# Layer 0's first stage reordered: x in one queue ahead of the weights, five norms in a row, the first query unit around pair 1's modulations

## The chip, the cores and the metric

One core of one Trainium2 chip runs the whole program. The metric is the device time of one execution in microseconds (us). The kernel before took 1410.67 us (median of 3 runs, 1410.13 to 1411.56).

## The reference

One inference step of a two-layer backbone, in fp32. Five tiles of 128 tokens are computed: tile 0 is the context, tiles 1 to 4 are the latents. Only the beginning of layer 0 is touched by the change:

```python
def ada_modulation(cvec, w_mod, b_mod):
    m = (jax.nn.silu(cvec) @ w_mod + b_mod)[..., None, :]
    shift, scale, gate = jnp.split(m, 3, axis=-1)
    return shift, scale, gate
...
    shift, scale, gate = ada_modulation(c, lw['w_mod'], lw['b_mod'])
    h = layer_norm(x) * (1 + scale) + shift
    br = split_projection(h @ lw['w_in'])
    qa = apply_rope(rms_norm(br['qa'], lw['q_norm']), cos, sin)
```

`x` is 640 x 1024, `w_mod` 1024 x 3072, `w_in` 1024 x 3584. Behind this come two attentions, a gated MLP, their projections, a merge and a layer norm; then the second layer does the same.

## The kernel before, in words

**Engines and order.** A list of events, `ORDER`, is written out by `first_stages`, `layer_order` and `attention`. Each engine walks the whole list and issues its own part of each event, so the order of events is the order on every engine. Semaphores join the engines. An event that comes early in the list and waits holds up all that follows it on its engine.

**The first stage.** `ln` is the statistics of the five token tiles on VectorE (line 1392 and line 1394), then a root and a shift on GpSimd (lines 1764 to 1769). `nx` is the normalised tile on ScalarE (line 1185). `ht` turns a tile on TensorE (eight transposes, line 1017) and copies it out of PSUM, on ScalarE for the tiles in `XT_ON_ACT` (line 1234) and on VectorE for the others (line 1491). `mod` is a product of the conditioning with 256 columns of the modulation weights, in two halves of 512 KB of weights each (line 956); ScalarE copies the row out (line 1193), and `col` turns it into columns (TensorE line 964, VectorE line 1540). Blocks p and 4 + p are pair p: the shifts and scales of the channel tiles 2p and 2p + 1. `h` makes one channel tile of the modulated input: ScalarE writes the rounded part `h_hi` (line 1201), VectorE the exact value `hf` (lines 1567 and 1569) and the remainder `h_lo` (line 1573).

**The weights.** SyncE loads units of 128 x 1024 weights into raw buffers in the order in which the program uses them (line 861); eight buffers serve until the modulations of layer 0 are in, then three. `split` turns a raw unit into a rounded part `w_hi` on ScalarE (line 1137) and a remainder `w_lo` on GpSimd (line 1780); four such pairs form a ring. `mm` is a unit's product for all five token tiles, three matmuls of 512 columns for each of two channel tiles (lines 887 to 889). The four units 0 to 3 of the queries `q_a` need the channel tiles of pair 0 to 3. Splits 0 to 3 are placed by hand; from then on `with_splits` puts split n into the list as soon as the unit in its ring place has been used and split 3 has been placed.

**After the first stage.** `table` makes rotary tables on VectorE (lines 1499 to 1503). `in` is what happens to a finished query tile: its squares on ScalarE (line 1251), their sum on VectorE (line 1448), the root on GpSimd (line 1765), the rotation on VectorE straight from PSUM (lines 1402 to 1405, the third of which frees the tile's PSUM bank), the scaling (line 1462). The next weights on TensorE are those of the gate `gT 0` (line 939).

**PSUM.** `bank_plan` walks the list once and gives each stage a bank out of eight, or an even pair, by which has been free longest; TensorE waits for the former holder of each bank to be drained.

**Queues.** In the kernel before, ScalarE's queue carries the constants (304 columns), x tile 0, `setup` (identity and masks, 512 columns), x tiles 2 and 4; SyncE's carries x tiles 1 and 3 and then all the weights.

Of the kernel before, what the change touches and what calls it, by code (L numbers as in the profile page):

```python
# [7 lines left out]
P = 128  # L8
# [41 lines left out]
XT_ON_ACT = (0, 4)  # L50
# [134 lines left out]
def first_stages(out):  # L185
# [193 lines left out]

def weight_units(order):  # L380
# [97 lines left out]
def bank_plan():  # L478
# [24 lines left out]
    for e in ORDER:  # L503
# [19 lines left out]
        elif kind == "cr" and e[3] == 0:  # L523
            take(e[2], 2, until=e[2])
        elif kind == "mm" and e[3] == 0:
            for t in range(T):
# [101 lines left out]
CONST_SIZE = 2 * P + 2 * KT_D + DEPTH * 2 * KT_D  # L628


def build(nc, a, outs):
    with ExitStack() as ctx:
# [22 lines left out]
        pick = consts[:, 0:2 * P].rearrange("p (s n) -> p s n", s=2)  # L655
        rope = sb("rope", [P, LAT, 2, HD])
        _c = 2 * P
# [98 lines left out]
        ln_b_loaded, keep_hi_made, kept = sem("ln_b_loaded"), sem("keep_hi_made"), sem("kept")  # L756
        state_out, final = sem("state_out"), sem("final")
# [83 lines left out]
        with nc.Block() as block:  # L841
            @block.sync
            def _(sp):
                for t in (1, 3):
# [32 lines left out]
            def _(pe):  # L877
# [29 lines left out]
                def unit_pass(e):  # L907
                    _, l, name, n = e
                    width = WIDTH[name]
                    nk = UNIT // width  # L910
                    u = USERS[e]
                    pe.wait_ge(w_ready, u + 1)
# [3 lines left out]
                    for t in range(T):  # L916
# [6 lines left out]
                    if not ends:  # L923
                        did(last, w_used)
# [21 lines left out]
                for e in ORDER:  # L946
# [12 lines left out]
                    elif kind == "col":  # L959
# [3 lines left out]
                        for n in range(2):  # L963
                            last = pe.matmul(ps[:, s, 2 * n:2 * n + 2], mod_row[:, buf, n * P:(n + 1) * P], pick[:, 1, 0:2],
                                             start=True, stop=True)
                        did(last, filled[s])
                    elif kind == "bc":
                        _, l, g = e
                        s = begin(e)
                        pe.wait_ge(mod_summed, 2 * GATE_MODS.index(("mod", l, 8 + g)) + 2)  # L970
                        for v in range(2):
                            last = pe.matmul(ps[:, s, v * COLS:(v + 1) * COLS], pick[:, 0, :], mod_row[:, v, :],
# [46 lines left out]
                    elif kind == "mm":  # L1019
                        unit_pass(e)  # L1020
# [91 lines left out]

# [833 lines left out]
```

## Time and profile before

| What | Value |
|---|---|
| Time, median of 3 (lowest to highest) | 1410.67 us (1410.13 to 1411.56) |
| Profiled execution, first to last instruction (its span) | 1406.3 us |
| Median less this span | 4.4 us |
| TensorE busy | 1353.3 us, 96% of the span |
| VectorE, ScalarE, GpSimd busy | 769.7, 623.7 and 693.0 us |
| Chain that ended last: TensorE's share | 86% |

The page gives the profiled execution's own time as its span; what lies around it is taken as the 4.4 us to the median. PE is TensorE's matmuls, PEld its weight loads, DVE is VectorE, ACT ScalarE, POOL GpSimd, SP SyncE; a q behind an engine's name is its queue of instructions or DMAs. The program is bound by TensorE: a piece of idle time on it, or work added to it, lengthens the execution, unless a later wait of TensorE shrinks by as much.

### The profile page before, as it was taken

The numbers are of one execution on the slowest core, as the hardware profiler recorded it, in microseconds if no ns is written. First come the engines' busy times: TensorE is split into PE (matmuls) and PEld (weight loads), VectorE is DVE, ScalarE is ACT, GpSimd is POOL, SyncE is SP. The second block draws the span as 40 slices with busy tenths as digits, with TensorE's granted clock in tenths as the row PEclk, the third lists the DMA queues.
The fourth block names the chain that finished last, engine by engine and source line by source line (L and its number), as shares of the span: only waits on it lengthen the run. The fifth ranks groups of instructions, "written<-read, shape, count | busy, mean of one in ns | idle before, by whom it ended". The sixth has DMA issues, their size and how long they took to land.

```text
span 1406.3 us, 22404 instructions
## 1 busy us (share of the span) xinstructions
PE 1353.3 (96%) x8624; PEld 1252.1 (89%) x8624; DVE 769.7 (55%) x1605; ACT 623.7 (44%) x1298; POOL 693.0 (49%) x500
## 2 busy tenths in 40 slices
PE   6998999999999999999999999999999999999997
PEld 4898989899888999999877988998989989999985
DVE  5756773263873511656694577722458715036557
ACT  4436876234764211213254478852367733222230
POOL 3455565334665354344663566642256554445453
PEclk9999999999999999999999999999999999999999
DMA  9312001122012244354321210012111042225321
GB/s 374 125 61 80 16 31 46 61 88 67 31 46 98 98 165 151 104 210 136 120 101 39 91 61 31 31 46 79 61 61 45 31 135 67 70 76 195 131 79 76
DMA packets 36762, 126.94 MB, mean 90 GB/s; under 512 B 5040, under 2 KB 5680, under 8 KB 36656
## 3 DMA queue, kind: packets, MB, share of 16 engines
q1 hardware_dynamic: 29952, 108.54, 22.5%
q10 hardware_dynamic: 6704, 16.97, 3.3%
q8 instruction: 69, 1.13, 0.3%
q14 instruction: 37, 0.30, 0.1%
HBM read 119.73 MB, written 5.77 MB: 89 GB/s over the span
## 4 chain that ended last, share of the span: by engine, by line
PE 86%; DVE 6%; POOL 3%; ACT 2%; issue 2%; DVEq 0%; POOLq 0%; ACTq 0%
PE ps L939 50%; PE ps L887 6%; PE ps L889 6%; PE ps L888 6%; PE ps L1082 4%; PE ps L1072 3%; PE ps L1074 2%; PE ps L1093 2%; PE ps L1094 2%; DVE x L1745 1%; PE ps L956 1%; POOL with_eps L1764 1%; POOL w_lo L1780 1%; POOL p_f_a L1806 1%; POOL rstd L1765 1%
## 5 line engine op out<-in xcount | busy, mean ns | idle before, releaser
L1780 POOL TENSOR_TENSOR w_lo<-raw,w_hi 128x1024 fp32r<-128x1024 f32 x148 | 361.9, 2452 | 265.3 <-ACT w_hi L1137 182.4
L939 PE MATMUL ps<-h_hi,w_hi 128*128 128x320 f32 x1280 | 295.7, 312 | 8.7 <-DVE g_c L1685 4.6
L939 PE MATMUL ps<-h_hi,w_lo 128*128 128x320 f32 x1280 | 292.0, 309 | 0.0
L939 PE MATMUL ps<-h_lo,w_hi 128*128 128x320 f32 x1280 | 291.5, 309 | 0.0
L939 PEld LDWEIGHTS ps<-h_hi,w_hi 128*128 128x128 f32 x1280 | 218.0, 188 | 25.4 <-DVE g_c L1685 6.0
L1137 ACT ACTIVATE w_hi<-raw 128x1024 fp32r<-128x1024 f32 x148 | 154.1, 1055 | 145.1 <-DMA raw<-in_weights 67.3
L939 PEld LDWEIGHTS ps<-h_hi,w_lo 128*128 128x128 f32 x1280 | 215.1, 188 | 1.8
L939 PEld LDWEIGHTS ps<-h_lo,w_hi 128*128 128x128 f32 x1280 | 215.2, 188 | 1.6
L887 PE MATMUL ps<-w_hi,h_hi 128*128 128x512 f32 (+1 forms) x360 | 129.3, 359 | 2.1 <-POOL w_lo L1780 2.0
L889 PE MATMUL ps<-w_hi,h_lo 128*128 128x512 f32 (+1 forms) x360 | 127.6, 354 | 0.0
L888 PE MATMUL ps<-w_lo,h_hi 128*128 128x512 f32 (+1 forms) x360 | 127.5, 354 | 0.0
L1826 POOL TENSOR_TENSOR merge<-merge,gy 128x640 f32<-128x640 f32 x32 | 53.2, 1664 | 139.9 <-DVE gy L1700 139.9
L1806 POOL TENSOR_TENSOR p_f_a<-p_f_a,inv 128x640 f32<-128x640 f32 (+1 forms) x68 | 84.2, 1241 | 68.1 <-DVE inv L1658 67.8
L1700 DVE TENSOR_TENSOR gy<-ps,sg 128x640 f32<-128x640 f32 x32 | 26.3, 821 | 151.6 <-PE ps L939 151.6
L1645 DVE TENSOR_REDUCE top<-ps 128x1 f32<-128x512 f32 (+1 forms) x128 | 84.0, 657 | 32.1 <-PE ps L1074 29.8
L1806 POOL TENSOR_TENSOR p_f_b<-p_f_b,inv 128x512 f32<-128x512 f32 (+1 forms) x68 | 67.0, 1001 | 68.3 <-DVE inv L1658 67.7
L1308 ACT ACTIVATE p_hi<-ps 128x512 fp32r<-128x512 f32 x144 | 85.5, 594 | 26.7 <-PE ps L1082 23.5
L1356 ACT ACTIVATE sg<-ps,pack 128x640 f32<-128x640 f32 x32 | 25.4, 794 | 158.3 <-PE ps L939 158.3
L939 PE MATMUL ps<-o_hi,w_hi 128*128 128x320 f32 x384 | 89.1, 313 | 1.9 <-DVE merge L1693 1.9
L939 PE MATMUL ps<-o_hi,w_lo 128*128 128x320 f32 x384 | 87.5, 309 | 0.0
L939 PE MATMUL ps<-o_lo,w_hi 128*128 128x320 f32 x384 | 87.5, 309 | 0.0
L1072 PE MATMUL ps<-k_hi,q_t 128*128 128x128 f32 (+2 forms) x224 | 81.1, 380 | 5.8 <-ACT p_f_b L1297 2.8
(182 smaller groups left out, 2615.5 us busy)
## 6 DMA issues: line engine op xcount, KB each, us to landing
raw<-in_weights SPq DMA_DIRECT2D x190, 512.0 KB, 3.3
raw_more<-in_weights SPq DMA_DIRECT2D x10, 512.0 KB, 10.5
x<-in_x_sample ACTq DMA_DIRECT2D x6, 512.0 KB, 9.8
x_mid<-x ACTq DMA_DIRECT2D x5, 512.0 KB, 2.6
x<-x_mid ACTq DMA_DIRECT2D x5, 512.0 KB, 6.0
y_sample<-x SPq DMA_DIRECT2D x3, 512.0 KB, 2.6
pack<-in_pack ACTq DMA_DIRECT2D x2, 528.0 KB, 6.2
x<-in_x_sample SPq DMA_DIRECT2D x2, 512.0 KB, 5.1
```

The source lines that it names most:

```text
L887: pe.matmul(out, st_hi, mv_hi, start=start, stop=False)
L888: pe.matmul(out, st_hi, mv_lo, start=False, stop=False)
L889: return pe.matmul(out, st_lo, mv_hi, start=False, stop=stop)
L939: last = pe.matmul(ps[:, s + half, 0:HALF], w[:, u % RING, cols], acts[:, k, half * HALF:(half + 1) * HALF], start=k == 0 and part == 0, s ...
L1072: pe.matmul(ps[:, s, col:col + width], q_t[:, head, t * P:(t + 1) * P], k_hi[:, kv, src], start=True, stop=False)
L1082: last = pe.transpose(ps[:, s, h * P:(h + 1) * P], p_part(br, g)[:, h, i * P:(i + 1) * P], ident)
L1137: did(act.activation(w_hi[:, n % RING, :], raw_tile(r), ACT.Copy), hi_made)
L1308: did(act.activation(p_hi[:, n % 3, :], ps[:, s, :], ACT.Copy), p_hi_made)
L1645: after(did(dve.tensor_reduce(best[:, h:h + 1], ps[:, s, 0:n * P], axis=AX.X, op=ALU.max)))
L1780: did(pool.tensor_tensor(w_lo[:, n % RING, :], raw_tile(r), w_hi[:, n % RING, :], ALU.subtract), w_ready)
L1806: did(pool.tensor_tensor(part, part, inv[:, c, heads].unsqueeze(2).to_broadcast(list(part.shape)), ALU.mult), over_sum)
L1826: did(pool.tensor_tensor(merge[:, j, :], merge[:, j, :], gy[:, j % 2, :], ALU.add), merged)
```

## The change

The events of the first stage come in another order. SyncE's queue carries x tiles 1 to 4 ahead of all weights, ScalarE's carries x tile 0 first. The constants lose their block of 128 x 128 ones (GpSimd now makes it with a memset of a tile `ones`), and `setup` comes in two loads: the identity at the beginning, the masks with the rotary table, behind a semaphore `masks_loaded`. Turned tile 0 is copied out of PSUM by VectorE now. The five `nx` come one after the other, each followed by the turn of the tile before it, and pair 0's modulations are set among the last of them. Query unit 0 is taken apart by token tiles (event `mp`): tiles 0 and 1, then pair 1's modulations, tile 2, pair 1's columns, tiles 3 and 4. Split p + 1 stands right behind `h` of pair p.

```diff
-XT_ON_ACT = (0, 4)
+XT_ON_ACT = (4,)
...
+    def tile(p, t):
+        return ("mp", 0, "q_a", p, t)
+
     turned = [(("nx", 0, t), ("ht", 0, t)) for t in ARRIVAL]
     (nx0, ht0), (nx1, ht1), (nx2, ht2), (nx3, ht3), (nx4, ht4) = turned
     other = KT_D // 2
-    out.extend([nx0, ("mod", 0, 0, 0), ("mod", 0, 0, 1), nx1, ht0, ht1, nx2, nx3, ("mod", 0, other, 0), ht2,
-                ("mod", 0, other, 1), nx4, ht3])
+    out.extend([nx0, nx1, ht0, nx2, ht1, nx3, ht2, nx4, ("mod", 0, 0, 0), ("mod", 0, 0, 1), ht3, ("mod", 0, other, 0),
+                ("mod", 0, other, 1), ht4])
     cols(0)
-    out.extend([("split", 0), ht4, ("h", 0, 0), ("h", 0, 1)])
-    mods(1)
+    out.append(("split", 0))
     for p in range(KT_D // 2):
-        if p:
-            out.extend(("h", 0, j) for j in (2 * p, 2 * p + 1))
-            out.append(("split", p))
+        out.extend(("h", 0, j) for j in (2 * p, 2 * p + 1))
+        if p + 1 < KT_D // 2:
+            out.append(("split", p + 1))
         if p == 1:
             out.append(("load", 0, "pack"))
-        if p + 1 < KT_D // 2:
-            if p:
-                mods(p + 1)
+        if p == 0:
+            out.extend(tile(p, t) for t in range(2))
+            mods(p + 1)
+            out.append(tile(p, 2))
+            cols(p + 1)
+            out.append(tile(p, 3))
+        elif p + 1 < KT_D // 2:
+            mods(p + 1)
             cols(p + 1)
         out.append(("mm", 0, "q_a", p))
...
+def unit_tiles(e):
+
+    return range(T - 1, T) if e[1:] == (0, "q_a", 0) else range(T)
...
-                for t in (1, 3):
+                for t in range(1, T):
                     sp.dma_start(x[:, t, :], x_source(t)).then_inc(x_in[t], 16)
...
+                load(x_in[0], x[:, 0, :], x_source(0))
                 load(const_loaded, consts[:, :], a["consts"])
-                load(x_in[0], x[:, 0, :], x_source(0))
-                load(setup_loaded, setup[:, :, :].rearrange("p s n -> p (s n)"), a["setup"])
-                for t in (2, 4):
-                    load(x_in[t], x[:, t, :], x_source(t))
+                load(setup_loaded, setup[:, 0, :], a["setup"][:, 0:P])
...
+                            load(masks_loaded, setup[:, 1:4, :].rearrange("p s n -> p (s n)"), a["setup"][:, P:4 * P])
                             load(rope_loaded, rope[:, :, :, :].rearrange("p t c d -> p (t c d)"), a["rope"])
...
+                            dve.wait_ge(masks_loaded, 16)
                             did(dve.tensor_copy(mask_r[:, :, :], setup[:, 1:4, :]), rounded)
...
+                did(pool.memset(ones[:, :], 1.0), zeroed)
```

How this stands on the engines, at three places. First ScalarE, from the copy of the last turned tile to the second `h` pair or second split. Before; `raw_more_67` is query unit 0, `gate_tanh` the modulation rows:

```order
L1137 ACTIVATE w_hi<-raw_more_67 128x1024
L1234 ACTIVATE xn_t<-ps 128x8x128
L1201 ACTIVATE h_hi<-xn_t,ada 128x128
L1201 ACTIVATE h_hi<-xn_t,ada 128x512
L1201 ACTIVATE h_hi<-xn_t,ada 128x128
L1201 ACTIVATE h_hi<-xn_t,ada 128x512
L1193 ACTIVATE gate_tanh<-ps 128x256 x2
```

Now, at the same place; `raw_more_68` is query unit 1:

```order
L1254 ACTIVATE xn_t<-ps 128x8x128
L1156 ACTIVATE w_hi<-raw_more_67 128x1024
L1221 ACTIVATE h_hi<-xn_t,ada 128x128
L1221 ACTIVATE h_hi<-xn_t,ada 128x512
L1221 ACTIVATE h_hi<-xn_t,ada 128x128
L1221 ACTIVATE h_hi<-xn_t,ada 128x512
L1156 ACTIVATE w_hi<-raw_more_68 128x1024
L1213 ACTIVATE gate_tanh<-ps 128x256 x2
```

Split 0 moved from ahead of the copy to behind it, and split 1 from behind `h` of pair 1 to behind `h` of pair 0.

Second TensorE, from the last turned tile to query unit 0. Before:

```order
L1017 MATMUL ps<-ident_r,xn 128x128 x8
L956 MATMUL ps<-raw_more_68,silu_c 32x256 x4
L956 MATMUL ps<-raw_more_69,silu_c 32x256 x4
L956 MATMUL ps<-raw_more_70,silu_c 32x256 x4
L956 MATMUL ps<-raw,silu_c 32x256 x4
L964 MATMUL ps<-const_tile,gate_tanh 128x2 x4
L887 MATMUL ps<-w_hi,h_hi 128x512
```

Now, from the end of token tile 1 to the start of token tile 3 of that unit (tiles 0 and 1 stand ahead of this, behind the columns of pair 0):

```order
L906 MATMUL ps<-w_hi,h_lo 128x512
L974 MATMUL ps<-raw_more_69,silu_c 32x256 x4
L974 MATMUL ps<-raw_more_70,silu_c 32x256 x4
L974 MATMUL ps<-raw,silu_c 32x256 x8
L904 MATMUL ps<-w_hi,h_hi 128x512
...
L906 MATMUL ps<-w_hi,h_lo 128x512
L982 MATMUL ps<-const_tile,gate_tanh 128x2 x4
L904 MATMUL ps<-w_hi,h_hi 128x512
```

The four halves of pair 1's modulations and its columns moved from ahead of the unit into it.

Third ScalarE around `h` of pair 3, at the end of the first stage. Before; `square` is the first query tile's:

```order
L1193 ACTIVATE gate_tanh<-ps 128x256 x2
L1201 ACTIVATE h_hi<-xn_t,ada 128x128
L1201 ACTIVATE h_hi<-xn_t,ada 128x512
L1201 ACTIVATE h_hi<-xn_t,ada 128x128
L1201 ACTIVATE h_hi<-xn_t,ada 128x512
L1137 ACTIVATE w_hi<-raw 128x1024 x4
L1251 ACTIVATE square<-ps 128x512 x2
```

Now:

```order
L1213 ACTIVATE gate_tanh<-ps 128x256 x2
L1156 ACTIVATE w_hi<-raw 128x1024 x2
L1221 ACTIVATE h_hi<-xn_t,ada 128x128
L1221 ACTIVATE h_hi<-xn_t,ada 128x512
L1221 ACTIVATE h_hi<-xn_t,ada 128x128
L1221 ACTIVATE h_hi<-xn_t,ada 128x512
L1156 ACTIVATE w_hi<-raw 128x1024
L1271 ACTIVATE square<-ps 128x512 x2
```

Since split 3 is placed earlier, `with_splits` puts splits 4 and 5 (gates 0 and 1) ahead of `h` of pair 3, which before stood ahead of splits 3 to 6. On GpSimd the seven remainders keep their order.

The bank plan comes out differently too. Gate 0 takes banks 2 and 3 in both kernels. Before, their last holders were the columns and the modulations of pair 3's second block; now bank 2 was last held by query tile 2, which VectorE drains in its rotation.

## Rows read from the trace of the kernel before

**Rows 1.** The page's busy times, share of the span, instructions.
```profile
PE 1353.3 (96%) x8624; PEld 1252.1 (89%) x8624; DVE 769.7 (55%) x1605; ACT 623.7 (44%) x1298; POOL 693.0 (49%) x500
```

**Rows 2.** Stretches: us, engines' busy time and instructions, clock, DMA share, GB/s.
```profile
9.00:26.20 17.20, 12.71 (x120) 8.55 (x121) 13.02 (x26) 12.34 (x16) 7.66 (x16) 1.00 1.03 411
26.20:36.30 10.10, 10.04 (x73) 7.61 (x73) 3.88 (x10) 4.02 (x7) 2.63 (x1) 1.00 0.96 372
```

**Rows 3.** Timeline, TensorE: start, duration, line, operation, count, idle before.
```profile
20.38 1.06 PE L1017 MATMUL ps<-ident_r,xn 128*128 128x128 f32 x8
25.32 1.02 PE L964 MATMUL ps<-const_tile,gate_tanh 128*128 128x2 f32 x8 [2.01 <-ACT gate_tanh L1193]
26.20 0.48 PE L887 MATMUL ps<-w_hi,h_hi 128*128 128x512 f32 x1
33.19 0.64 PE L956 MATMUL ps<-raw,silu_c 128*32 128x256 f32 x8
35.05 1.24 PE L964 MATMUL ps<-const_tile,gate_tanh 128*128 128x2 f32 x8
43.15 0.64 PE L956 MATMUL ps<-raw_more,silu_c 128*32 128x256 f32 x8
59.83 0.45 PE L939 MATMUL ps<-h_hi,w_hi 128*128 128x320 f32 x2
```

**Rows 4.** Timeline of the first stage, VectorE, ScalarE and GpSimd.
```profile
7.86 1.29 DVE L1392 BATCH_NORM_STATS2 bn<-x 128x6 f32<-128x512 f32 x2 [7.86 <-DMA x<-in_x_prompt]
10.86 1.24 ACT L1185 ACTIVATE xn<-x,nmr,rstd 128x1024 f32<-128x1024 f32 x1 [5.49 <-POOL nmr L1769]
20.14 1.05 ACT L1137 ACTIVATE w_hi<-raw_more 128x1024 fp32r<-128x1024 f32 x1
21.26 2.38 POOL L1780 TENSOR_TENSOR w_lo<-raw_more,w_hi 128x1024 fp32r<-128x1024 f32 x1 [3.22 <-ACT w_hi L1137]
21.48 1.02 ACT L1234 ACTIVATE xn_t<-ps 128x1024 f32<-128x1024 f32 x1 [0.30 <-PE ps L1017]
22.62 2.29 ACT L1201 ACTIVATE h_hi<-xn_t,ada 128x128 fp32r<-128x128 f32 x4
23.64 0.53 DVE L1569 TENSOR_SCALAR hf<-xn_t,ada 128x512 f32<-128x512 f32 x1
24.21 0.82 DVE L1573 TENSOR_TENSOR h_lo<-hf,h_hi 128x640 fp32r<-128x640 f32 x1
```

**Rows 5.** Single DMA issues (at 0.72, 1.17 and 44.1 us): count, KB, us to landing.
```profile
x<-in_x_sample SPq DMA_DIRECT2D x1, 512.0 KB, 4.1
x<-in_x_prompt ACTq DMA_DIRECT2D x1, 512.0 KB, 6.7
raw<-in_weights SPq DMA_DIRECT2D x1, 512.0 KB, 3.7
```

**Rows 6.** VectorE beside GpSimd: timeline; then durations min/median/max by line.
```profile
49.86 10.28 POOL L1780 TENSOR_TENSOR w_lo<-raw,w_hi 128x1024 fp32r<-128x1024 f32 x4 [7.33 <-ACT w_hi L1137]
52.66 2.42 DVE L1501 TENSOR_SCALAR pack<-pack 128x128 f32<-128x128 f32 x1
L1501 DVE TENSOR_SCALAR pack<-pack x2: 220/1318/2416, 52.7 to 671.1; 128x128 f32<-128x128 f32 x2
L1573 DVE TENSOR_TENSOR h_lo<-hf,h_hi x8: 824/826/827, 24.2 to 49.4; 128x640 fp32r<-128x640 f32 x8
L1719 DVE TENSOR_TENSOR m_lo<-merge,m_hi x16: 806/820/3014, 659.4 to 1349.2; 128x640 fp32r<-128x640 f32 x16
```

**Rows 7.** Timeline behind pair 3's columns, ScalarE and VectorE.
```profile
46.54 2.29 ACT L1201 ACTIVATE h_hi<-xn_t,ada 128x128 fp32r<-128x128 f32 x4 [1.01 <-DVE ada L1540]
60.73 0.69 DVE L1448 TENSOR_REDUCE ssq<-square 128x8 f32<-128x512 f32 x1
65.97 0.42 DVE L1405 TENSOR_TENSOR rot_s<-ps,table 128x256 f32<-128x256 f32 x1
```

**Rows 8.** Stretch at the program's end, columns as in rows 2.
```profile
1400.00:1402.00 2.00, 0.00 (x0) 0.00 (x0) 1.50 (x2) 0.00 (x0) 1.59 (x2) 0.61 0.00 0
```

More of the change, by code:

```diff
@@ L524, in bank_plan @@
             take(e[2], 2, until=e[2])
+        elif kind == "mp" and e[3] == 0:
+            stage = ("in", e[1], e[2], e[4])
+            take(stage, 1, until=stage)
         elif kind == "mm" and e[3] == 0:
-            for t in range(T):
+            for t in unit_tiles(e):
                 stage = ("out", e[1], 0, t) if e[2] == "out0" else ("in", e[1], e[2], t)
@@ L627 @@
 PACK_SIZE = _at
-CONST_SIZE = 2 * P + 2 * KT_D + DEPTH * 2 * KT_D
+CONST_SIZE = 2 + 2 * KT_D + DEPTH * 2 * KT_D
 def build(nc, a, outs):
@@ L654, in build @@
         ident = ident_r[:, :].bitcast(F32)
-        pick = consts[:, 0:2 * P].rearrange("p (s n) -> p s n", s=2)
+        pick = consts[:, 0:2]
+        ones = sb("ones", [P, P])
         rope = sb("rope", [P, LAT, 2, HD])
-        _c = 2 * P
+        _c = 2
         c_in = consts[:, _c:_c + 2 * KT_D].rearrange("p (s j) -> p s j", s=2)
@@ L756, in build @@
         ln_b_loaded, keep_hi_made, kept = sem("ln_b_loaded"), sem("keep_hi_made"), sem("kept")
+        masks_loaded = sem("masks_loaded")
         state_out, final = sem("state_out"), sem("final")
@@ L905, in in_ring, with unit_pass @@
                     return w_hi[:, u % RING, :], w_lo[:, u % RING, :]
-                def unit_pass(e):
-                    _, l, name, n = e
+                def unit_pass(e, tiles, closes):
+                    l, name, n = e[1:4]
                     width = WIDTH[name]
                     nk = UNIT // width
-                    u = USERS[e]
-                    pe.wait_ge(w_ready, u + 1)
+                    u = USERS[("mm", l, name, n)]
+                    if tiles[0] == 0:
+                        pe.wait_ge(w_ready, u + 1)
                     acts = (m_hi, m_lo) if name == "out0" else (h_hi, h_lo)
@@ L915, in unit_pass @@
                     ends = n == KT_D // nk - 1
-                    for t in range(T):
+                    for t in tiles:
                         stage = ("out", l, 0, t) if name == "out0" else ("in", l, name, t)
@@ L922, in unit_pass @@
                             did(last, filled[PLACE[stage][0]])
-                    if not ends:
+                    if closes and not ends:
                         did(last, w_used)
@@ L963, in _ @@
                         for n in range(2):
-                            last = pe.matmul(ps[:, s, 2 * n:2 * n + 2], mod_row[:, buf, n * P:(n + 1) * P], pick[:, 1, 0:2],
+                            last = pe.matmul(ps[:, s, 2 * n:2 * n + 2], mod_row[:, buf, n * P:(n + 1) * P], pick,
                                              start=True, stop=True)
@@ L969, in _ @@
                         s = begin(e)
+                        pe.wait_ge(zeroed, 3)
                         pe.wait_ge(mod_summed, 2 * GATE_MODS.index(("mod", l, 8 + g)) + 2)
                         for v in range(2):
-                            last = pe.matmul(ps[:, s, v * COLS:(v + 1) * COLS], pick[:, 0, :], mod_row[:, v, :],
+                            last = pe.matmul(ps[:, s, v * COLS:(v + 1) * COLS], ones[:, :], mod_row[:, v, :],
                                              start=True, stop=True)
@@ L1019, in _ @@
                     elif kind == "mm":
-                        unit_pass(e)
+                        unit_pass(e, unit_tiles(e), True)
+                    elif kind == "mp":
+                        unit_pass(e, range(e[4], e[4] + 1), False)
                     elif kind == "cr":
@@ L1908, in lay_out_small @@
     strips = np.arange(P)
-    pick = np.zeros((P, 2, P), np.float32)
-    pick[:, 0, :] = 1.0
+    pick = np.zeros((P, 2), np.float32)
     for v in range(2):
-        pick[strips % 32 == v, 1, v] = 1.0
+        pick[strips % 32 == v, v] = 1.0
     q_pos, k_pos = np.arange(P)[:, None], np.arange(P)[None, :]
```

## The prediction

> **What bounds the kernel.** I read the page's busy times first: TensorE is busy for 96% of the span [rows 1], so the question is only where it idles. Then the stretches of the beginning: from 9.0 to 26.2 us it is busy for 12.71 of 17.20 us, from 26.2 to 36.3 for 10.04 of 10.10 [rows 2]. So whatever the reordering gains must come out of the time ahead of 26.2 us, where query unit 0 starts, and whatever gap it opens behind that is paid in full. Then the timelines, engine by engine, for what releases what [rows 3, 4, 7], and the DMA issues and the durations of lines that run beside GpSimd [rows 5, 6].
>
> **Term 1: the norms and turns start earlier.** Before, x tile 0 landed at 7.86 [rows 4], 6.7 us after its issue behind the constants; x tile 1, first in its queue, took 4.1 from an issue at 0.72 [rows 5], so it was there at 4.8. Now tile 0 is first in its queue and shares the DMA engines with tile 1 alone. It lands between 4.8 and 7.3 (the issue at 0.72 plus 4.1 or 6.7, give or take); I take 5.6, near the first-in-queue row, a little later since two tiles of full size share. From landing to the first `nx` were 10.86 - 7.86 = 3.0 us, and `nx` takes 1.24 [rows 4], so turns start at 9.9. From there TensorE has five turns at 1.06, four modulation halves at 0.46 (33.19 to 35.05 is four) [rows 3], together 7.2, and I add 1.2 for its slower first turns: the last turn ends at 18.3, its copy (1.02) at 19.4. Call the end of that copy E. Before it was 21.48 + 1.02 = 22.50 [rows 4]. Gain so far 3.1 us. The other edits here cost nothing: the smaller constants and identity travel behind x, the memset of ones runs while GpSimd waits for the first statistics, the masks are loaded some 10 us before their use, and VectorE's extra copy of tile 0 falls between its last statistics and the last turn. If that cover failed, one copy is about 1.0.
>
> **Term 2: the first query unit.** Before, unit 0 with pair 1's modulations and columns ended at 33.19, which is 10.69 us behind E; the modulations ran in the wait for `h`, beside an idle of 2.01 [rows 3]. Now they are inside the unit and cost TensorE their full 1.86 + 1.0. What the unit waits for, counted from E: split 0 now stands behind the copy, so `w_hi` ends at E + 1.05 and `w_lo` (2.38) at E + 3.6 [rows 4]. The `h_hi` pairs (2.29 for both) end at E + 2.3 and E + 3.4, then split 1 follows at once, `w_hi` until E + 4.5.
>
> Whether GpSimd's remainder holds VectorE decides the rest. The row: beside four remainders from 49.86 a scaling of 128 x 128 took 2.42 us, and the same line took 0.22 in layer 1; an op of the same size and kind as `h_lo` reached 3.01 where its median is 0.82 [rows 6]. `h_lo` itself has never been longer than 0.827 [rows 6], but before none ran inside a remainder: split 0's ended ahead of the first `h_lo` at 24.21 [rows 4].
>
> The Trainium skill (SBUF — State Buffer, section "SBUF: two separate sides") says that an op of VectorE with two SBUF inputs and a GpSimd op take the shared port pair as an exclusive lock for the whole instruction. By that rule `h_lo` is held; by its own eight rows it would not be. The trace's m_lo row agrees with the rule: 3.01 us against 0.82.
>
> I go by the held rows. *Held:* `h_lo` of channel tile 0 waits for split 0's remainder, until E + 4.3; the next `hf` and `h_lo` meet split 1's remainder, which starts at about E + 4.5 and blocks until E + 6.9; `hf` (0.53) and `h_lo` (0.82) then end at E + 8.1. The second product of token tile 0 waits for that. A unit of five tiles and two channel tiles is 43.15 - (35.05 + 1.24) = 6.86, so 0.69 a product [rows 3]; nine are left, 6.2, with 2.9 of modulations and columns: unit 0 ends at E + 17.2 = 36.6, against 33.19: +3.4. *Not held:* `h_lo` of tile 1 ends at E + 4.9, the unit at E + 14.0 = 33.4: +0.2. So even then the 3.1 us gained are given back, because the modulations no longer fill a wait.
>
> **Between.** Pairs 2 and 3 keep their period, 43.15 - 33.19 = 9.96 [rows 3]: their `h` and splits are ready ahead of the unit, and the raw buffers that wait for splits 0 and 1 are refilled some 5 us ahead of use. Cost 0; were one refill late, up to 3.7 [rows 5].
>
> **Term 3: `h` of pair 3 behind splits 4 and 5.** Count from M, the start of pair 3's modulations (43.15 before). ScalarE must first do splits 4 and 5, whose raw buffers are freed by pair 3's own modulations at M + 0.5 and M + 0.9; a load takes 3.7 [rows 5], so they land at M + 4.2 and about M + 5.4. Splits 4 and 5 end at M + 5.4 and M + 6.5, the `h_hi` pairs at M + 7.6 and M + 8.8; before, they began at 46.54 = M + 3.4 [rows 7]. Unit 2 ends at M + 9.96, the second product of unit 3 wants `h_lo` of tile 7 at M + 10.65. *Not held:* it is there at M + 9.9, no cost. *Held:* the remainders of splits 4 and 5 run from M + 5.4 to about M + 10.9 with `h_lo` of tile 6 between them, then split 6's from M + 11.1, and `h_lo` of tile 7 ends behind that at M + 14.7: TensorE waits 4.1.
>
> **Term 4: gate 0 waits for query tile 2's bank.** Before, the first sum of squares began at 60.73 and the third rotation of the next tile ended at 65.97 + 0.42, that is 5.66 later [rows 7], and gate 0 had started at 59.83 = M + 16.7 [rows 3] without asking for it. Now it asks. *Not held in term 3:* the tables on VectorE end at about M + 14.0 (one of their ops meets split 6's remainder), bank 2 is free at M + 19.7, TensorE is there at M + 16.8: 2.9. *Held:* token tile 1 of unit 3 ends at M + 16.8, its squares 0.7 later, bank 2 is free at M + 23.1, TensorE is there at M + 20.9: 2.2. The lower bound of this term is 0, if the rotation came within the 2.8 us of token tiles 3 and 4.
>
> **Sum.** Held twice: 3.4 + 4.1 + 2.2 = 9.7, with M's 0.1 rounded in, 9.8. To this I add 0.8 for TensorE's clock: at the program's end, with nothing left for TensorE, the granted clock reads 0.61 in the stretch from 1400 to 1402 [rows 8], a mean of its two levels (1.2 and 2.4 GHz). Now TensorE does nothing from E to E + 4.3, little until E + 8.1, and waits 4.1 in term 3. A fall costs between 0 and about 2.5 each time. Total +10.6: the profiled execution 1406.3 to 1416.9, the median, 4.4 above it, 1421.3. Behind gate 0 both kernels have the same order, and the delay stays.
>
> **Rivals.**
> 1. *Held only once.* The first place alone: 3.4 + 2.9 = +6.3, 1417.0; the second alone: 0.2 + 6.3 = +6.5, 1417.2. For it: the second place hangs on the landing of two loads within a microsecond. Against: both times GpSimd has work queued when VectorE comes.
> 2. *Not held at all,* as `h_lo`'s eight rows would have it: 0.2 + 2.9 = +3.1, 1413.8. Against: the rows of lines 1501 and 1719.
> 3. *The earlier start carries through.* If x tile 0 lands at 4.8 and all turns take 1.06, E is 17.4; unheld, unit 0 ends at 31.4, 1.8 early, and if bank 2 comes free behind token tile 4 too, the end is at 1408.9; with a last 1 us from a sooner last turn, 1407.9. It decides from the point where `h_lo` of tile 1 is ready by E + 4.9 and gate 0 finds its bank drained. Against: gate 0's wait is in the order of the engines whatever x does.
> 4. *Worse:* the clock falls at both places and E is 1 us later: +14 or so, 1425.
>
> **Chances.** Held twice 0.55, held once 0.18, not held 0.14, rival 3 0.07, rival 4 0.06. The predicted time is 1421.3, the likeliest case alone spans 1418 to 1424. With 1413.5 to 1424.5 I leave out rival 3, rival 4 and the lower part of "not held". About 0.2% (2.8 us) is what a measurement of this kernel can tell from no change. Faster by more than that: 0.04, the best of rival 3; within it: 0.10, the rest of rival 3 and part of "not held"; slower 0.86.
>
> **What would show it.** Right: the copy of the last turned tile ends near 19.4; `h_lo` rows of 1.5 us and more beside GpSimd's first two remainders; an idle of TensorE of about 4 and then 3 us around the first product of unit 0; one of about 4 in unit 3 ahead of its second product; gate 0's first matmul waiting about 2 us for VectorE's rotation; pair 2's modulations at about 36.6 and gate 0 at about 70. Wrong: `h_lo` at 0.83 throughout, or gate 0 starting without a wait, or E later than 20.5, which would mean that x's landing was misjudged.

## The result

The changed kernel takes 1423.01 us (median of 4, 1419.68 to 1423.60) against 1411.12 (1410.13 to 1413.22) for the kernel before in the same rounds: a ratio of 1.0077, 95% interval 1.0064 to 1.0091. The forecast was 1421.3. The profiled execution has a span of 1421.7 us and took 1423.48, so 1.8 us lie around a span, not the 4.4 that the prediction took. With 1.8, the execution of before behind the rows took 1406.3 + 1.8 = 1408.1 (worked out, not timed), some 3 us under its kernel's median; the section on the prediction says what that did to the sum.

The first stage of the changed kernel comes first, all engines (start, duration, engine and line, operation, count, idle time before and what ended it). It answers to [rows 3] and [rows 4].

```profile
5.62 1.29 DVE L1412 BATCH_NORM_STATS2 bn<-x 128x6 f32<-128x512 f32 x2 [5.62 <-DMA x<-in_x_prompt]
9.99 5.26 PE L1036 MATMUL ps<-ident_r,xn 128*128 128x128 f32 x24 [9.99 <-ACT xn L1205]
18.22 1.09 PE L1036 MATMUL ps<-ident_r,xn 128*128 128x128 f32 x8
19.35 1.02 ACT L1254 ACTIVATE xn_t<-ps 128x1024 f32<-128x1024 f32 x1 [0.61 <-PE ps L1036]
20.27 1.05 ACT L1156 ACTIVATE w_hi<-raw_more 128x1024 fp32r<-128x1024 f32 x1
21.40 2.35 POOL L1802 TENSOR_TENSOR w_lo<-raw_more,w_hi 128x1024 fp32r<-128x1024 f32 x1 [6.80 <-ACT w_hi L1156]
22.50 1.93 DVE L1594 TENSOR_TENSOR h_lo<-hf,h_hi 128x640 fp32r<-128x640 f32 x1 [0.99 <-ACT h_hi L1221]
24.61 2.58 DVE L1590 TENSOR_SCALAR hf<-xn_t,ada 128x512 f32<-128x512 f32 x1
27.22 0.82 DVE L1594 TENSOR_TENSOR h_lo<-hf,h_hi 128x640 fp32r<-128x640 f32 x1
24.57 0.76 PE L904 MATMUL ps<-w_hi,h_hi 128*128 128x512 f32 x1 [4.47 <-DVE h_lo L1594]
28.10 0.80 PE L904 MATMUL ps<-w_hi,h_hi 128*128 128x512 f32 x1 [1.91 <-DVE h_lo L1594]
39.31 1.93 PE L974 MATMUL ps<-raw_more,silu_c 128*32 128x256 f32 x32
```

x tile 0 lands 2.2 us sooner, and the copy of the last turned tile ends at 20.37 instead of 22.50. From there the gain is lost: `h_lo`, 0.82 us without company, takes 1.93 beside split 0's remainder, and `hf`, 0.53 before, takes 2.58 beside split 1's. TensorE waits 4.47 and 1.91 us for them, and pair 2's modulations begin at 39.31 against 33.19.

Now the end of the first stage, ScalarE, GpSimd, VectorE, TensorE. Pair 3's modulations begin at 49.30 (43.15 before).

```profile
53.34 1.06 ACT L1156 ACTIVATE w_hi<-raw 128x1024 fp32r<-128x1024 f32 x1 [1.65 <-DMA raw<-in_weights]
54.63 1.06 ACT L1156 ACTIVATE w_hi<-raw 128x1024 fp32r<-128x1024 f32 x1 [0.23 <-DMA raw<-in_weights]
55.60 2.28 ACT L1221 ACTIVATE h_hi<-xn_t,ada 128x128 fp32r<-128x128 f32 x4
54.48 4.76 POOL L1802 TENSOR_TENSOR w_lo<-raw,w_hi 128x1024 fp32r<-128x1024 f32 x2 [5.82 <-ACT w_hi L1156]
60.59 2.35 POOL L1802 TENSOR_TENSOR w_lo<-raw,w_hi 128x1024 fp32r<-128x1024 f32 x1 [1.35 <-ACT w_hi L1156]
56.89 3.03 DVE L1594 TENSOR_TENSOR h_lo<-hf,h_hi 128x640 fp32r<-128x640 f32 x1 [3.23 <-ACT h_hi L1221]
60.67 2.95 DVE L1594 TENSOR_TENSOR h_lo<-hf,h_hi 128x640 fp32r<-128x640 f32 x1
60.06 0.47 PE L904 MATMUL ps<-w_hi,h_hi 128*128 128x512 f32 x1 [0.71 <-DVE h_lo L1594]
63.67 0.79 PE L904 MATMUL ps<-w_hi,h_hi 128*128 128x512 f32 x1 [2.68 <-DVE h_lo L1594]
73.88 0.42 DVE L1425 TENSOR_TENSOR rot_s<-ps,table 128x256 f32<-128x256 f32 x1
74.40 0.53 PE L957 MATMUL ps<-h_hi,w_hi 128*128 128x320 f32 x2 [1.54 <-issue]
82.47 0.56 PE L957 MATMUL ps<-h_hi,w_hi 128*128 128x320 f32 x2 [0.36 <-ACT g_t L1362]
```

Both `h_lo` of pair 3 are held by a remainder, TensorE waits 0.71 and 2.68 us in unit 3, and gate 0 starts 0.1 us after the rotation has left query tile 2's bank. The profile calls that wait of 1.54 "issue", since no semaphore event of its list ends there; the bank experiment below shows what it is. The row at 82.47 is gate 1's first matmul behind the turn of query tile 1, at 67.82 in the kernel before. It is the landmark that the experiments are read by, since the order behind it is the same in all kernels.

Third, the stretches around the two places (us, busy time and count of TensorE, its weight loads, VectorE, ScalarE, GpSimd; granted clock, DMA share, GB/s), beside 1.00 in [rows 2].

```profile
20.37:24.57 4.20, 0.00 (x0) 0.03 (x1) 2.87 (x4) 4.07 (x6) 2.40 (x2) 0.68 1.01 401
24.57:28.10 3.53, 1.62 (x4) 0.81 (x4) 3.44 (x3) 0.00 (x0) 2.33 (x1) 0.50 0.48 168
28.10:32.20 4.10, 4.10 (x9) 2.81 (x10) 0.00 (x0) 0.00 (x0) 0.00 (x0) 0.51 0.31 111
63.67:72.75 9.08, 9.08 (x27) 7.03 (x27) 5.38 (x11) 1.20 (x2) 1.92 (x2) 0.67 0.17 58
```

While TensorE waits, its clock falls to the lower level, 1.2 GHz, and stays there when work has come back. Nine matmuls behind the second wait take 4.10 us, 0.43 each from start to start where 0.23 is usual; in unit 3 the first fourteen take 6.07 (63.67 to 69.74). At 0.23 these would be about 2.3 and 3.3: 1.8 and 2.8 us that are no wait and yet lost.

### The profile page after: what moved, and what is told of

Same layout as the page of the kernel before. It is cut to its first block, busy times and chain, and to the rows that moved or that the text cites. A ratio compares the mean times of both kernels' runs of the same rounds, so it can differ in the third digit from the quotient of the medians.

```text
span 1421.7 us, 22406 instructions
## 1 busy us (share of the span) xinstructions
PE 1360.2 (96%) x8624; PEld 1257.1 (88%) x8624; DVE 769.5 (54%) x1606; ACT 623.5 (44%) x1297; POOL 692.9 (49%) x501
## 4 chain that ended last, share of the span: by engine, by line
PE 85%; DVE 6%; POOL 3%; ACT 2%; issue 2%; DMA 1%; DVEq 0%; POOLq 0%; ACTq 0%
PE ps L957 49%; PE ps L904 6%; PE ps L906 6%; PE ps L905 6%; PE ps L1103 4%; PE ps L1093 3%; PE ps L1095 2%; PE ps L1114 2%; PE ps L1115 2%; PE ps L974 1%; DVE x L1766 1%; POOL with_eps L1785 1%; POOL w_lo L1802 1%; POOL p_f_a L1828 1%; PE ps L1122 1%
## 5 line engine op out<-in xcount | busy, mean ns | idle before, releaser
L904 PEld LDWEIGHTS ps<-w_hi,h_hi 128*128 128x128 f32 x360 | 69.0, 192 | 24.4 <-POOL w_lo L1802 9.3
```

The lines of the kernel that those rows point to most:

```text
L904: pe.matmul(out, st_hi, mv_hi, start=start, stop=False)
```

## The experiments

All are timed against the kernel before on their own chip (median 1411.4 to 1412.5 us). The changed kernel itself is 1423.01, beside a median of 1411.12 of the kernel before. These medians differ by up to 1.4 us, so a difference of an experiment from 1423.01 carries an error of that size; where it matters, the difference of the ratios is given too.

**1. Split 1 late.** Split p + 1 stands behind `h` of pair p only for p = 1 and 2; split 1 goes behind pair 1's modulations.

```diff
-        if p + 1 < KT_D // 2:
+        if 0 < p < KT_D // 2 - 1:
             out.append(("split", p + 1))
...
             mods(p + 1)
+            out.append(("split", p + 1))
             out.append(tile(p, 2))
```

> The changed kernel with split 1 placed behind pair 1's modulations instead of right behind h of pair 0; all else as changed. Theory (GpSimd's remainder holds VectorE for a whole instruction): the first h_lo is still held by split 0 until about 24.4 us, but the second hf falls from 2.58 to 0.54 us and the second h_lo ends near 25.8 instead of 28.0; pair 2's modulations start near 37.1 instead of 39.31, the whole about 2 us below the changed kernel (about 1421). Rival (the unit is late because of the modulations inside it and TensorE's half clock, the hold is nothing): pair 2's modulations stay at 39.3, the time at 1423.

1420.13 us (1418.84 to 1421.38), ratio 1.0052 (1.0036 to 1.0069): 2.9 us less than the change, where the theory had 2. VectorE's `hf` and second `h_lo`, and the clock:

```profile
23.97 0.53 DVE L1591 TENSOR_SCALAR hf<-xn_t,ada 128x512 f32<-128x512 f32 x1
24.54 0.83 DVE L1595 TENSOR_TENSOR h_lo<-hf,h_hi 128x640 fp32r<-128x640 f32 x1
24.00:28.00 4.00, 4.00 (x11) 2.86 (x12) 1.33 (x3) 0.00 (x0) 0.00 (x0) 0.61 0.52 185
```

With nothing of split 1 on GpSimd, `hf` takes 0.53 again and TensorE has one wait, of 4.47, not two. Part of the fall of the clock stays.

**2. `h` of pair 3 first.** Splits 4 and on are put in only from `h` of pair 3 on, as in the kernel before.

```diff
-        started = started or e == ("split", RING - 1)
+        started = started or e == ("h", 0, KT_D - 1)
```

> The changed kernel with splits 4 and 5 behind h of pair 3 again; all else as changed. Theory: no h_lo of pair 3 is held, TensorE does not wait in unit 3 and keeps its full clock there, but gate 0 still waits for query tile 2's bank, some 3 us: gate 0 starts at about 69.4 (20 us behind pair 3's modulations) instead of 74.40, the time about 5 us lower, 1418. Rival (the bank alone makes gate 0 late): gate 0 stays at 74.4, since the wait for the bank only grows by what unit 3 gains, and the time stays at 1423.

1422.69 us (1421.59 to 1423.18), ratio 1.0072 (1.0057 to 1.0087): 0.3 less than the change (0.7 by the ratios), no clear difference, where the theory had some 5. The time is the rival's, but not its place for gate 0, which starts at 70.80. VectorE behind `h_lo` and TensorE at gate 0:

```profile
55.94 0.83 DVE L1594 TENSOR_TENSOR h_lo<-hf,h_hi 128x640 fp32r<-128x640 f32 x1
56.68 2.56 DVE L1520 CAST mask_r<-setup 128x384 fp32r<-128x384 f32 x1
70.80 0.87 PE L957 MATMUL ps<-h_hi,w_hi 128*128 128x320 f32 x2 [4.29 <-issue]
```

Unit 3 has no wait any more. But the masks (0.35 in the changed kernel) and the tables behind them meet the remainders now, so that the rotation that frees the bank ends only at 70.69, and gate 0 waits 4.29 us for it. There the clock falls (0.50 from 70.80 to 76), and gate 1 is at 81.56, 0.9 sooner. The wait had only changed its place.

**3. Another bank for gate 0.** Banks 3 and 4, which query tile 2 doesn't hold.

```diff
-            take(e[2], 2, until=e[2])
+            take(e[2], 2, 3 if e[2] == ("gT", 0, "a", 0) else None, until=e[2])
```

> The changed kernel with gate 0 put into banks 3 and 4, which nothing holds; all else as changed. Theory: gate 0 starts when unit 3 ends, at 72.75 instead of 74.40, 1.6 us less in all (1421.4). Rival (VectorE is late anyway and its next product is waited for instead): a wait of the same size at the first query transpose or at gate 1, and the time stays at 1423.

1417.26 us (four executions from 1416.08 to 1417.28, two at 1420.45 and 1422.49), ratio 1.0043 (1.0029 to 1.0057), where the theory had 1421.4. In the profiled one, VectorE's and GpSimd's rows for `h_lo` of tile 7 and split 6, and gate 0:

```profile
59.39 0.82 DVE L1594 TENSOR_TENSOR h_lo<-hf,h_hi 128x640 fp32r<-128x640 f32 x1
59.41 3.05 POOL L1802 TENSOR_TENSOR w_lo<-raw,w_hi 128x1024 fp32r<-128x1024 f32 x1 [1.45 <-ACT w_hi L1156]
66.52 0.45 PE L957 MATMUL ps<-h_hi,w_hi 128*128 128x320 f32 x2
```

Gate 0 has no wait, so the 1.54 of "issue" was the bank. The rest of the gain is a race: here `h_lo` starts 0.02 us ahead of split 6's remainder, takes its 0.82, and the remainder takes 3.05 instead of 2.35; in the changed kernel the remainder starts 0.08 us ahead (60.59 and 60.67) and `h_lo` takes 2.95. The edit touches nothing ahead of gate 0, so this race can fall either way in the changed kernel too: in the trace of experiment 8, which is edited at unit 0 only, this `h_lo` takes 0.83, and then gate 0 waits 3.25 for the bank. With the other bank the won race counts. That the two longer executions are those where the remainder wins is likely, but they have no trace.

**4. Remainders in pieces.** Splits 0 to 6 take their remainder in four instructions of 256 columns. The work is the same.

```diff
-                        did(pool.tensor_tensor(w_lo[:, n % RING, :], raw_tile(r), w_hi[:, n % RING, :], ALU.subtract),
-                            w_ready)
+                        for q in range(4 if n < 7 else 1):
+                            c = slice(q * COLS, (q + 1) * COLS) if n < 7 else slice(0, UNIT)
+                            last = pool.tensor_tensor(w_lo[:, n % RING, c], raw_tile(r)[:, c], w_hi[:, n % RING, c], ALU.subtract)
+                        did(last, w_ready)
```

> The changed kernel with the remainders of splits 0 to 6 made in four instructions of 256 columns instead of one of 1024; the same numbers. Theory (held for one whole instruction): each held instruction of VectorE waits for a piece of some 0.6 us instead of a remainder of 2.4: no h_lo or hf above 1.6 us, the second h_lo ends near 26 instead of 28.0, that of channel tile 7 near 60 instead of 63.6 where pair 3's modulations start at about 47.5, and the time is 5 to 8 us lower (about 1416.5). Rival (the two engines share bandwidth, or GpSimd's work as a whole comes first): the h_lo end where they did, and the time stays at 1423 or rises by the extra instructions.

1417.45 us (1416.83 to 1418.75), ratio 1.0038 (1.0023 to 1.0053): 5.6 less than the change (5.5 by the ratios).

```profile
23.02 0.99 DVE L1594 TENSOR_TENSOR h_lo<-hf,h_hi 128x640 fp32r<-128x640 f32 x1 [0.98 <-ACT h_hi L1221]
24.60 0.96 DVE L1590 TENSOR_SCALAR hf<-xn_t,ada 128x512 f32<-128x512 f32 x1
68.56 0.53 PE L957 MATMUL ps<-h_hi,w_hi 128*128 128x320 f32 x2 [3.10 <-issue]
```

VectorE's instructions wait for a quarter of a remainder only: 0.99 for 1.93, 0.96 for 2.58. A hold by the instruction is what makes this difference; a mere sharing of bandwidth would not depend on how the work is cut. The Trainium skill (SBUF — State Buffer, section "SBUF: two separate sides") calls the pair of ports that the two engines share a lock that is held for the whole instruction; the rows agree. Gate 0's wait for the bank has grown to 3.10, since TensorE comes sooner.

**5. `h` first and the other bank.** Edits 2 and 3 together.

> The changed kernel with both edits of the second and third experiment: h of pair 3 ahead of splits 4 and 5, and gate 0 in banks 3 and 4, which query tile 2 doesn't hold. Each alone measured 1422.69 and 1417.26. Theory (the second experiment's gain was given back by the wait for query tile 2's bank and by the clock that falls in it): no wait in unit 3, none at gate 0, gate 1 at about 74.5 instead of 82.47, as in the best execution of the bank experiment; 1415 to 1417, and no execution above 1419, because no remainder can hold h_lo of tile 7 any more. Rival (the place of h is worth nothing): the same as the bank alone with its two executions above 1420.

1415.45 us (1414.86 to 1417.03), ratio 1.0033 (1.0022 to 1.0045); gate 1 at 73.61. As the theory had it: beside edit 2 alone it is 7.2 us less, so the bank had swallowed that edit's gain; beside edit 3 alone it is 1.8 less (1.4 by the ratios), and no execution lies above 1417.03.

**6. All four edits.** 1, 2, 3, and split 0 back ahead of the last turned tile.

```diff
-                ("mod", 0, other, 1), ht4])
+                ("split", 0), ("mod", 0, other, 1), ht4])
     cols(0)
-    out.append(("split", 0))
```

> The changed kernel with four edits: split 0 back ahead of the last turned tile's copy, split 1 behind pair 1's modulations, h of pair 3 ahead of splits 4 and 5, gate 0 in banks 3 and 4. What is left of the change is x in one queue, the five norms in a row and unit 0 around pair 1's modulations. Theory (three waits and the clock falls that they bring made the whole loss): unit 0 is held nowhere, its first product starts at about E + 3 = 23 and pair 2's modulations at about 34, against 33.19 before; no wait in unit 3 and none at gate 0, which starts at about 61; 1411 to 1413.5, that is 0 to +1 against the kernel before in the same rounds. Rival (the modulations inside unit 0 cost their 2.9 us whatever the splits do, and the earlier E doesn't pay for it): 1414 to 1416.

1412.75 us (1411.20 to 1413.63), ratio 1.0010 (1.0001 to 1.0020). TensorE at the first product and at pair 2's modulations, and a stretch:

```profile
22.62 0.47 PE L904 MATMUL ps<-w_hi,h_hi 128*128 128x512 f32 x1 [2.66 <-DVE h_lo L1594]
35.03 1.93 PE L974 MATMUL ps<-raw_more,silu_c 128*32 128x256 f32 x32
24.00:28.00 4.00, 3.90 (x13) 2.88 (x17) 0.04 (x1) 0.00 (x0) 0.00 (x0) 0.57 0.52 206
```

10.3 of the 11.9 us are gone (gate 1 at 69.95). What is left of the change, x in one queue, the norms in a row and the unit around the modulations, gains nothing: the kernel is 0.1% slower, within the 0.2% that the prediction took as the limit of what can be told. That the sooner E pays for the modulations that lost their cover is argued, from pair 2's modulations at 35.03 beside 33.19 before; no run takes the two apart, and split 0's place was not tried alone.

**7. The queues alone, in the kernel before.**

```diff
-                for t in (1, 3):
+                for t in range(1, T):
...
+                load(x_in[0], x[:, 0, :], x_source(0))
                 load(const_loaded, consts[:, :], a["consts"])
-                load(x_in[0], x[:, 0, :], x_source(0))
...
-                for t in (2, 4):
-                    load(x_in[t], x[:, t, :], x_source(t))
```

> The kernel before with one edit: x tile 0 first in ScalarE's queue, x tiles 1 to 4 in SyncE's queue ahead of all weights. The order of the engines stays. Theory (the first norms start 2 us earlier, and in the order of before the modulations fill the wait for h, so that the gain arrives): x tile 0 at about 5.6 instead of 7.86, the copy of the last turned tile ends at about 20.4 instead of 22.5, query unit 0 starts at about 24.1 instead of 26.2; 2 us faster than the kernel before. Rival (the modulation weights, now behind four tiles of x, land later than TensorE asks for them in this order, which has two halves of them ahead of the first turned tile): E stays at 22 to 24 and the time is within 1.5 us of before, or slower.

1412.63 us (1410.08 to 1414.89), ratio 1.0006 (0.9997 to 1.0016): no difference, the rival's case. TensorE's first modulation half:

```profile
12.20 2.27 PE L956 MATMUL ps<-raw,silu_c 128*32 128x256 f32 x16 [12.20 <-DMA raw<-in_weights]
```

x tile 0 is there at 5.87, but the first modulation weights come at 12.20 instead of 9.47, and the order of before asks for them ahead of the first turn. The new queue needs the new order, and the other way round.

**8. Transposes that nothing reads, at the wrong side of a wait.** 32 of them ahead of the first product and 12 ahead of the second, in the changed kernel.

```diff
+                        if ready is not None and stage == ("in", 0, "q_a", 0) and kk < 2:
+                            spare = b if kk == 0 else begin(("in", 0, "q_a", 1))
+                            for j in range((32, 12)[kk]):
+                                pe.transpose(ps[:, spare, 0:P], xn[:, 4, 0:P], ident)
                         if ready is not None:
                             pe.wait_ge(ready, stage[1] * KT_D + kk + 1)
```

> The changed kernel with 44 small transposes on TensorE that nothing reads: 32 ahead of the first product of query unit 0, where it waits 4.47 us, and 12 ahead of the second, where it waits 1.91. Nothing else moves. Theory (the idle time brings the clock down, and the half clock costs time of its own): the granted clock stays at 1.00 from 24.6 to 32.2, the nine matmuls that ran there behind the second wait at 0.43 us each run at 0.23, so unit 0 ends 1.8 to 2.0 us earlier, and pair 2's modulations start at about 37.4 instead of 39.31; 1421.1. Rival A (the clock follows something else than TensorE's idleness, such as the load of the whole chip at that time): the clock reads 0.50 there all the same and the time stays at 1423.0. Rival B (it falls a little later instead): same sum, another place.

1423.99 us (1422.76 to 1424.11), ratio 1.0091 (1.0076 to 1.0106). The transposes and a stretch:

```profile
24.22 5.93 PE L917 MATMUL ps<-ident_r,xn 128*128 128x128 f32 x32 [3.70 <-POOL w_lo L1806]
24.00:28.00 4.00, 3.78 (x18) 3.78 (x19) 3.96 (x4) 0.86 (x1) 2.55 (x2) 0.50 0.59 203
```

The test failed by its place: the unit waits for split 0's remainder first, so the transposes began at 24.22, at the lower clock, and put the first product off to 29.91. The clock reads 1.00 again from 30 us on, behind this work, but the time tells nothing on the theory.

**9. The same ahead of that wait,** on the kernel of experiment 5; the 12 stay ahead of the second product.

```diff
+                    if tiles[0] == 0 and e[:4] == ("mp", 0, "q_a", 0):
+                        spare = begin(("in", 0, "q_a", 0))
+                        for j in range(32):
+                            pe.transpose(ps[:, spare, 0:P], ident, ident)
                     if tiles[0] == 0:
                         pe.wait_ge(w_ready, u + 1)
```

> The kernel of the experiment with h of pair 3 first and gate 0 in banks 3 and 4 (1415.45), with transposes on TensorE that nothing reads: 32 ahead of the wait for split 0's remainder, so that they begin right behind the columns of pair 0 at about 20.1, and 12 ahead of the second product of query unit 0. In the first attempt they stood behind that wait and began at 24.2, when the clock was already down. Theory (TensorE's idle time brings the clock down, and that costs time of its own): the granted clock reads 1.00 from 20 to 32, the nine matmuls behind the second wait run at 0.23 us instead of 0.43, pair 2's modulations start at 37.1 instead of 38.98, gate 1 at 71.7 instead of 73.61; 1413.6. Rival A (the clock falls there whatever TensorE does): 0.50 in the same stretch, 1415.5. Rival B (the sooner M meets the same releases in unit 2 and 3): pair 2's modulations earlier by 1.9, gate 1 not.

1413.70 us (1413.26 to 1414.36), ratio 1.0015 (1.0007 to 1.0024): 1.75 less than experiment 5 (2.5 by the ratios).

```profile
20.54 3.69 PE L936 MATMUL ps<-ident_r 128*128 128x128 f32 x32
28.73 0.50 PE L904 MATMUL ps<-w_hi,h_hi 128*128 128x512 f32 x1 [1.30 <-DVE h_lo L1602]
28.00:32.00 4.00, 3.27 (x29) 2.25 (x33) 0.67 (x1) 0.00 (x0) 0.00 (x0) 1.00 0.41 131
```

The hold of VectorE is the same, and the second product starts no sooner, but the clock reads 1.00 and the nine matmuls behind it take 2.29 us (28.73 to 31.02). The stretch from 28.10 takes 4.10 in the changed kernel. So the fall at unit 0 is a cost of its own, made by TensorE's idle time.

**10. All four edits, and transposes in three waits:** 18 at unit 0, 12 ahead of the turn of the last key tile in the first attention, 14 ahead of its first scores.

```diff
+                            if (l, br, t) == (0, "a", LAST_KT):
+                                for j in range(12):
+                                    pe.transpose(ps[:, s, 0:P], ident, ident)
                             pe.wait_ge(staged, NO[("in", l, "kv_" + br, t)] + 1)
...
                             pe.wait_ge(zeros_ready, l + 1)
+                            if (l, br) == (0, "a"):
+                                for j in range(14):
+                                    pe.transpose(ps[:, s, 0:P], ident, ident)
```

> The kernel of the experiment with all four edits (1412.75), with transposes on TensorE that nothing reads at three places: 18 in the wait of 2.66 us ahead of query unit 0, 12 ahead of the turn of the last key tile in the first attention (a wait of 1.84) and 14 ahead of its first scores (a wait of 1.93), where the granted clock read 0.50 for some 7 us behind the waits. Theory (what is left of the loss is the half clock behind these waits): unit 0 ends 1.5 to 1.9 us earlier, and the stretch behind the first scores 3 us; 1408 to 1409, below the kernel before. Rival (the transposes come into the way of the work they wait for, or the clock falls at a later place instead): 1411 to 1413.

1408.51 us (1407.96 to 1409.00), ratio 0.9980 (0.9970 to 0.9989): below both kernels, 4.2 under experiment 6. Where that kernel read 0.50 from 120 to 126, this one reads:

```profile
120.00:122.00 2.00, 1.80 (x14) 1.83 (x15) 0.67 (x1) 0.00 (x0) 2.00 (x2) 1.00 0.76 260
```

**11. The kernel before with the transposes of the attention alone.**

> The kernel before with the same transposes that nothing reads at the two places of the first attention alone. In the profiled execution of before the granted clock read 0.61 and 0.53 from 120 to 124 behind these waits, and its executions lie between 1408.6 and 1413.1 us. Theory (the scatter of the kernel before is the length of this fall, 3.3 us in the profiled execution and about 7 in slower ones): the clock reads 1.00 from 116 to 130, and all executions lie within 1 us of each other, at 1406 to 1408. Rival (the scatter comes from the first stage's landings): the same scatter, lower by 1.6 at most.

1411.12 us (1408.79 to 1411.97), ratio 0.9997 (0.9989 to 1.0006). The theory missed. A stretch of the first stage, pair 2's modulations, and the transposes at the scores:

```profile
24.00:28.00 4.00, 2.91 (x13) 2.55 (x14) 3.39 (x9) 2.61 (x6) 0.00 (x0) 0.74 1.00 372
34.59 0.64 PE L957 MATMUL ps<-raw,silu_c 128*32 128x256 f32 x8
119.96 1.75 PE L1064 MATMUL ps<-ident_r 128*128 128x128 f32 x14 [1.53 <-DVE k_lo L1606]
```

From 116 to 132 the clock does read 1.00. But in this execution it falls at unit 0, where the one in [rows 2] kept it, and pair 2's modulations come at 34.59 instead of 33.19. And the last fourteen transposes began only when the wait was over, and put the scores off by another 1.5 us. How much of the scatter of the kernel before either place makes stays open; that it goes with the clock is told by its 32 executions beside experiments 9 to 12: the two shortest (1408.32 and 1408.51) have a mean granted clock of 0.997, the four longest (1412.71 to 1413.28) of 0.993.

**12. TensorE busy ahead of the first turn:** 20 matmuls of ones, on the kernel of experiment 6.

```diff
+                        if t == ARRIVAL[0] and l == 0:
+                            pe.wait_ge(zeroed, 3)
+                            for j in range(20):
+                                pe.matmul(ps[:, s, 0:P], ones[:, :], ones[:, :], start=True, stop=True)
```

> The kernel of the experiment with all four edits (1412.75), with 20 matmuls of ones by ones on TensorE ahead of the first turned tile, that nothing reads. It asks why E came 1.0 us later than forecast: the first 24 turns took 4.26 to 5.26 us for 3.2 of work at the later rate. Theory (TensorE comes out of its idle beginning at a slow rate, whatever the granted clock reads): the 24 turns take 3.3 to 3.6 from the first norm on, or wait between tiles for the norms, whose pace is VectorE's 1.44 a tile; the last turned tile up to 1 us earlier and the time down by as much, 1411.8. Rival (VectorE's statistics pace the norms and the DMA engines the modulations' weights): E as it was, 1412.8.

1413.98 us (1412.01 to 1416.13), ratio 1.0021 (1.0012 to 1.0031). The matmuls began only at 8.32, took 6.56 us and held up the turns until 14.72, so the time answers nothing. The durations of the turns do (line, engine, operation, count: nanoseconds least/median/most, first and last start), here and in the changed kernel:

```profile
L1040 PE MATMUL ps<-ident_r,xn x40: 272/273/329, 14.7 to 21.3; 128*128 128x128 f32 x40
L1036 PE MATMUL ps<-ident_r,xn x40: 272/421/448, 10.0 to 19.0; 128*128 128x128 f32 x40
```

Behind work, 24 transposes take 2.78 us; out of idleness 4.26 to 5.35 in the ten other traces of the new order, though the clock reads 1.00 there too. The norm of tile 2 would allow about 4.1 there, an estimate from its end in two of them; the rest is the rate.

## Why the prediction came out as it did

*The sign and the places held.* Slower, at the four places named: the sooner start lost at unit 0, nothing between, a wait in unit 3, a wait of gate 0 for the bank. The profiled execution, however, is the prediction's fourth rival (clock down at both places, E 1 us later: +14), which had 0.06, and not its first case. It is 15.4 us longer than the execution of before behind the rows; the sum said 10.6. Two steps failed, the rate of the first turns and the price of the clock, and a third, the reference, hid them.

*Term 1, the rate of the first turns.* x at 5.62 (5.6 said; the upper bound, 0.72 + 6.7, is 7.4 and not 7.3), turns from 9.99 (9.9 said), but E at 20.37 and not 19.4. The step "I add 1.2 for its slower first turns" was too small: 24 turns took 5.26 for 3.2 of work, 2.1 too many. This is TensorE's rate, not the pace of the norms: the turns are slow one by one, 0.42 us at the median where experiment 12 has 0.27. At that later rate the norms would have set the pace: tile 2's ends at 13.08, so the 24 turns would have ended at about 14.2 instead of 15.25, an estimate.

*Term 2, held.* From E, `h_lo` of tile 0 was forecast at 4.3 and came at 4.1, that of tile 1 at 8.1 and came at 7.7, only that split 1's remainder held `hf` and not `h_lo`. So the hold is right in kind and size, and experiments 1 and 4 take it away by two different ways. The step that failed is "nine are left, 6.2": three of the nine products ran at the lower clock. The unit ended at E + 18.9, not E + 17.2.

*Between.* 49.30 - 39.31 = 9.99; 9.96 and cost 0 were said.

*Term 3.* Splits 4 and 5 ended at M + 5.1 and M + 6.4 (5.4 and 6.5 said), the last `h_lo` at M + 14.3 (14.7). That of tile 6, which was to slip between two remainders, missed the gap and was held too; it cost 0.71, the second wait 2.68, together 3.4 for 4.1.

*Term 4.* TensorE waited 1.54, not 2.2, but gate 0 stood at M + 25.1 instead of M + 23.1, since the lower clock in unit 3 brought TensorE and query tile 2 later alike.

*The clock.* This term was mis-sized: 0.8 in the sum, with up to 2.5 a fall as a bound, and no row that gives either figure. Both falls came, and cost 1.8 and 2.8. The sum ends at gate 0, which came 14.6 us later than before (74.40 and 59.83) instead of 10.6. Of these 4.0, E gave 1.0; unit 0 was 1.7 longer than forecast, about its fall of 1.8; the way from M to gate 0 was 2.0 longer, the fall's 2.8 less the 0.3 and 0.7 by which the last `h_lo` and the wait for the bank came out smaller; and 0.8 had been allowed for. All this is good to a few tenths. From gate 0 to the end another 0.8 came on, 0.3 of it in one wait of the first attention (1.83 for 1.53), which makes the 4.8 between 10.6 and 15.4.

*What hid it.* The prediction added 4.4 for what lies around the span. It is 1.8; the other 2.6 was that the profiled execution of before was shorter than its kernel usually is. Its clock was 1.00 through the first stage [rows 2], and experiments 7 and 11 show traces of before's own order where it falls there (0.57 from 28 to 32, and 0.74 from 24 to 28). So +4.8, most of it from the clock and the turns, met -2.6 from the reference: 1423.5, the profiled execution. The median lies 0.5 below that and so within 1.7 us of 1421.3, by luck nearer than the working deserved.

## What to carry to other kernels

Before an instruction of VectorE that has a row of its own is moved, look at what GpSimd runs at the place it comes to: a remainder of 2.4 us turned 0.5 and 0.8 into 2.6 and 3.0, and cutting it into quarters gave half of the loss back. Price a new wait of TensorE as the wait and, if the clock falls in it, the matmuls at half rate behind it (nine and fourteen here, 1.8 and 2.8 us); where it can't be removed, transposes that nothing reads keep the clock, if they stand ahead of the semaphore that TensorE waits for. And take a wait's removal as a gain only when the next one behind it is gone too: here `h` alone gave 0.3, the bank alone 5.8 and both 7.6 (0.7, 4.8 and 6.2 by the ratios).

## What the runs showed beside

- VectorE and GpSimd don't share in these rows: one goes through at its usual length and the other waits. Hundredths of a microsecond decided 2 us of `h_lo` (experiment 3), fewer than the recorded starts can tell: in experiment 8's trace the remainder is recorded 0.01 us ahead (62.50 and 62.51), and yet `h_lo` takes its 0.83 and the remainder 3.07.
- The hold strikes instructions with one SBUF tensor as input as well: `hf` 0.53 to 2.58, the cast of the masks 0.35 to 2.56.
- The granted clock read 1.00 in the first 20 us, where 24 transposes took 5.26 us, and 1.00 later, where they take 2.78. The Trainium skill (TensorE: Matmul & The Clock Gate, "Part 1: The HAM clock gate (the "warmup" mystery)") says that the trace's clock events on trn2 have been seen to be unreliable; at the very beginning the durations are what should be read.
- The stretch at the lower clock behind the first attention's waits was 3.3 us long in the execution of before shown (120 to 124) and 7 in that of experiment 6 (120 to 127), behind the same two waits (1.53 and 1.83 us there, 1.84 and 1.93 here). The 32 executions of the kernel before beside experiments 9 to 12 lay between 1408.32 and 1413.28, those of experiment 10, whose trace has no fall ahead of the program's end, between 1407.96 and 1409.00.
